# Who makes the low halves of the second block's weight chunks: VectorE between its scan steps instead of GpSimd between its tables

**Profile.** How to read it: one execution, slowest core, us unless ns; L and a number is a source line. 1 busy time by engine, 2 the same in 40 slices (tenths; PEclk the granted TensorE clock), 3 DMA queues, 4 the chain that set the end, 5 groups by cost and what they waited for, 6 DMA issues and landing times.

```text
span 3634.7 us, 54641 instructions
## 1 busy us (share of the span) xinstructions
PE 3372.9 (93%) x23312; PEld 2260.2 (62%) x23312; DVE 1771.5 (49%) x2916; ACT 975.5 (27%) x1825; POOL 460.3 (13%) x807
## 2 busy tenths in 40 slices
PE   7989998898999998999999979888898999999999
PEld 5778877873444435877877733322345755678887
DVE  4677367742000014688886431111347688644543
ACT  3522252222100103466664021100136311320000
POOL 1133113300110100000000000000030577000000
PEclk7999999999999998999999989999998999999999
DMA  6332333158999993122212669999830222331331
GB/s 260 102 97 58 120 128 99 45 216 306 396 398 402 383 372 119 70 82 76 77 59 71 208 241 421 421 421 421 301 91 4 70 64 62 89 122 52 122 105 58
DMA packets 327010, 655.15 MB, mean 180 GB/s; under 512 B 75504, under 2 KB 254704, under 8 KB 268016
## 3 DMA queue, kind: packets, MB, share of 16 engines
q1 hardware_dynamic: 314064, 627.40, 46.9%
q0 software_dynamic: 7200, 18.35, 1.7%
q10 hardware_dynamic: 5504, 5.90, 0.5%
HBM read 622.23 MB, written 29.36 MB: 179 GB/s over the span
## 4 chain that ended last, share of the span: by engine, by line
PE 70%; DVE 12%; DMA 11%; ACT 4%; issue 2%; POOL 1%; SPq 1%; DVEq 0%; ACTq 0%; POOLq 0%
PE ps L2239 12%; PE ps L1914 11%; DMA arena<-moe_w_down 5%; PE ps L1924 5%; PE ps L1509 4%; PE ps L1504 4%; PE ps L1500 4%; PE ps L2443 2%; PE ps L2440 2%; PE ps L2451 2%; DMA arena<-moe_w_up 2%; PE ps L1841 2%; DVE arena L4064 2%; ACT arena L2999 1%; PE ps L2177 1%
## 5 line engine op out<-in xcount | busy, mean ns | idle before, releaser
L1914 PE MATMUL ps<-arena 128*64 128x512 f32 x1560 | 364.0, 603 | 33.4 <-DMA arena<-moe_w_down 12.3
L1914 PE MATMUL ps<-deep,arena 128*64 128x512 f32 x1512 | 350.1, 600 | 21.9 <-DMA deep<-moe_w_up 8.4
L1500 PE MATMUL ps<-h_second,w_rest 128*128 128x512 f32 (+1 forms) x1088 | 360.2, 348 | 1.8 <-DVE h_second L3328 1.5
L3755 DVE SCALAR_TENSOR_TENSOR arena<-arena,ps 128x512 f32<-128x512 f32 (+1 forms) x48 | 30.2, 656 | 593.8 <-PE ps L1914 593.8
L1914 PEld LDWEIGHTS ps<-arena 128*64 128x64 f32 x1560 | 105.2, 137 | 258.8 <-issue 193.7
L1914 PEld LDWEIGHTS ps<-deep,arena 128*64 128x64 f32 x1512 | 102.2, 137 | 234.1 <-issue 186.9
L1500 PEld LDWEIGHTS ps<-h_second,w_rest 128*128 128x128 f32 x1088 | 206.3, 190 | 29.8 <-DVE h_second L3328 3.7
L1504 PE MATMUL ps<-h_first,w_rest 128*128 128x512 f32 (+1 forms) x576 | 204.0, 370 | 2.1 <-DVE arena L3271 1.5
L4064 DVE TENSOR_TENSOR arena<-arena,ps 128x512 f32<-128x512 f32 x86 | 58.4, 686 | 255.6 <-ACT arena L3243 140.1
L2654 ACT ACTIVATE w_rest<-arena 128x1024 fp32r<-128x1024 f32 (+1 forms) x88 | 124.8, 1440 | 101.2 <-DMA arena<-w_in 75.2
L1233 POOL TENSOR_TENSOR w_rest<-arena,w_rest 128x1024 fp32r<-128x1024 f32 (+1 forms) x38 | 109.7, 2912 | 253.2 <-DVE h_rest L4064 160.3
(11 more groups left out here) (592 smaller groups left out, 7045.6 us busy)
## 6 DMA issues: line engine op xcount, KB each, us to landing
deep<-moe_w_up SPq DMA_DIRECT2D x74, 1024.0 KB, 11.9
arena<-moe_w_gate SPq DMA_DIRECT2D x71, 1024.0 KB, 13.8
arena<-moe_w_down SPq DMA_DIRECT2D x70, 1024.0 KB, 13.3
deep<-moe_w_down SPq DMA_DIRECT2D x58, 1024.0 KB, 9.1
deep<-moe_w_gate SPq DMA_DIRECT2D x57, 1024.0 KB, 9.6
arena<-moe_w_up SPq DMA_DIRECT2D x54, 1024.0 KB, 10.2
arena<-ada_w SPq DMA_DIRECT2D x48, 1024.0 KB, 7.1
arena<-w_in SPq DMA_DIRECT2D x44, 512.0 KB, 4.0
```

Source lines behind the costliest of these rows:

```text
L1500: rests = lambda k: pe.matmul(out, wh[:, k, cols_], hT_lo[k][:, x], start=False, stop=(tail_from is not None and k == KD - 1))
L1914: mm = pe.matmul(out if len(w.shape) == 2 else out.rearrange("p (g c) -> p g c", c=CW), x, w_, **flags)
```

**Starting point.**

- time, median of 3: 3640.44 us (3638.47 to 3643.44)
- profiled execution: 3636.54 us, span 3634.7 us
- TensorE busy: 3372.9 us (93%)
- VectorE busy: 1771.5 us (49%)
- ScalarE busy: 975.5 us (27%)
- GpSimd busy: 460.3 us (13%)

**Computes.**

```python
h = rms_norm_2(x, mix_norm_g[i])
(u, c_b, c_c, c_x, q, k_c, ..., nsa_gates, mix_gates) = split_projection(h @ w_in[i])
y_ssm = s5_mixer(u, ...)      # complex scan over the tokens, 32 groups of 64 states
y_conv = short_conv_mixer(c_x, c_b, c_c, conv_w[i], conv_w_out[i])
y_attn = nsa_mixer(q, k_c, ...)
gates = jax.nn.sigmoid(mix_gates...).reshape(bsz, seq, MIX_BRANCHES, D_MODEL)
mixed = gates[:, :, 0] * y_ssm + gates[:, :, 1] * y_conv + gates[:, :, 2] * y_attn
x = x + mixed @ w_out[i]
```

**Patch.** All 32 rests of `bu`, `cc`, `cx`, `cb` and the gates' `mg` move from GpSimd to VectorE; GpSimd makes the eight tables and nothing else here. VectorE makes six rests ahead of the branches, and the others after the first scan step of a unit, each time those of the next unit (in unit 0 also that of its own last chunk, `cb`). The semaphore on which TensorE waits for a rest follows from the lists. Leads, loads, steps and units stay.

```diff
-POOL_RESTS = [x for x in SPLITS if x in FIRST_GIN or x[0] == "gz" or x[0] == "gout" and x[2] == 0 or x in BRANCH + GATES]
+POOL_RESTS = [x for x in SPLITS if x in FIRST_GIN or x[0] == "gz" or x[0] == "gout" and x[2] == 0]
...
-            def gate_rests(m):
-
-                for x in (1, 2):
-                    chunk_rest(("mg", x, m))
-
-            tables(0)
-            tables(1)
-            pool.wait_ge(s.h_rest, MIX_H2 + KD)
-            for item in BRANCH:
-                chunk_rest(item)
-            tables(2)
-            gate_rests(0)
-            tables(3)
-            gate_rests(1)
-            gate_rests(2)
-            tables(4)
-            gate_rests(3)
-            tables(5)
-            gate_rests(4)
-            tables(6)
-            gate_rests(5)
-            gate_rests(6)
-            tables(7)
-            gate_rests(7)
+            for b in range(NST // 2):
+                tables(b)
...
                     tt(tile_of(h2_lo, k), h2[:, k, :], mix_hi[k][:, :].bitcast(F32), ALU.subtract, s.h_rest)
+                for item in BRANCH[0:6]:
+                    chunk_rest(item)
                 v.do(dve.memset(zpad[:, 0:2], 0.0))
...
                     s5_step(STEP_AT[u, 0])
+                    if u == 0:
+                        chunk_rest(BRANCH[6])
+                    for item in [(x, u + 1) for x in ("cc", "cx", "cb")] if u < 3 else [("mg", x, u - 3) for x in (1, 2)] if u + 1 < UNITS else ():
+                        chunk_rest(item)
                     if u < 4:
                         conv_unit(u)
```

**Effect.** New time over old: 1.0028, so close to no change.

The kernel became slower: 3649.62 us (3646.11 to 3652.38) against 3640.44 us, ratio 1.0028 with a 95% interval of 1.0019 to 1.0037, so 9.2 us more. The forecast of 3635.5 us lay on the wrong side, and the time lies outside its range.

A forecast was written before the change was run, and what follows sets the result against it. TensorE in the convolution units, VectorE and TensorE in turns in the gate units, were taken to bound the stretch. 9 us gained less 4 us lost gave 5 us net and 3635.5 us, range 3628 to 3643.

The forecast's parts named there:

- VectorE's work falls, since 26 rests of 1.16 us are cheaper than the slowdown that GpSimd's rests cause: Stretch from 2853 to 3124 us: 30 us of rests come to VectorE, 39 us of slowdown go, some 9 us gained.
- The wait of 7.7 us for GpSimd goes: One gate chunk: TensorE's 7.7 us wait for a rest behind a GpSimd table goes, within the 9 us gained.
- Seven gate units shrink from 161 to 152 us, as TensorE needs 150 us and VectorE 144: Gate units, 2937 to 3098 us: seven take 152 instead of 161 us, 9 us gained, the 7.7 us wait included.
- The last chunk of unit 0 costs 4 us, in a part that TensorE bounds: Unit 0: the last chunk's rest now follows the first step, done near 2871.2, wanted at 2867.14: 4 us lost.
- The strongest way to the other side, about 3646 us: Every unit: rests delay what follows by 1.16 to 2.3 us, ending near 3646 us; 0.09 for slower by over 0.2%.

**Why the prediction was wrong.**

The kernel became 9.2 us slower (ratio 1.0028, 1.0019 to 1.0037), and 5 us faster was forecast. **The main cause is the place of the rests in VectorE's order: four of them stand behind a scan step while TensorE already waits for them.** With the same rests on the same engine, but that of the last chunk of unit 0 (the first convolution unit) made ahead of the first scan step and that of each unit's first gate chunk made in the middle of a step, the kernel took 3629.96 us instead of 3649.62 us: 18.9 us less, each taken against the kernel before as timed beside it.

- *VectorE's work falls, since 26 rests of 1.16 us are cheaper than the slowdown that GpSimd's rests cause.* Right. It was put at 30 us in and 39 us out; measured were 31.5 us in and 42.0 us out, 10.5 us less work in the stretch of the change.

- *The wait of 7.7 us for GpSimd goes.* Right, but the same pass then waited three times for VectorE in the gate units, 4.30, 4.70 and 3.97 us.

- *Seven gate units shrink from 161 to 152 us, as TensorE needs 150 us and VectorE 144.* This is the step that failed. The whole gate part, all eight gate units from the first one's scan step on, went from 184.5 to 190.0 us. The sum compared two totals of work and took the larger, with 2 us for waiting. It did not follow one rest through the order: in a unit that follows one with two steps, VectorE comes to the rest after two steps, and TensorE wants it when its own earlier work is done, some 4 us sooner. TensorE then owes VectorE 11 us of products before the next step's input, during which VectorE idled 8.32, 8.62 and 8.07 us. Each two units took about 50 us, with neither engine full. Seen from TensorE, the waits that were to go did go (7.7 us for GpSimd, and 5.2 us for a scan step that ran beside GpSimd's rests), but 13.0 us of waits for VectorE's rests took their place: its idle time in the gate part went from 15.2 to 17.7 us, and its busy time for the same work from 169.4 to 172.2 us. With the first gate chunk's rest inside the step, before the turning back, the idle times were 2.68, 3.40 and 2.55 us, and the gate part took 175.8 us: 8.7 us less than before. That is near the 9 us that had been forecast, but it took another order to get it; what the order of this change took away was missed.

- *The last chunk of unit 0 costs 4 us, in a part that TensorE bounds.* The wait was right, 3.98 us, but the part grew by 6.3 us, from 79.4 to 85.7. The mis-sized term is the price of a wait: the seven products after it took 3.35 us, where seven such took 1.75 us without a wait before them. Together with a second wait of 0.24 us that makes 5.8 of the 6.3 us. The granted clock over the 4 us behind the wait was 0.57 on average, so part of it ran at 1.2 GHz, the lower of its two levels, and 1.00 in the stretches before and after. The Trainium skill, "TensorE: Matmul & The Clock Gate", section "HAM oscillation — how this bites in real kernels", states that TensorE comes back with a throttled clock after gaps of idle time; the trace agrees, with the 0.57 here and 0.52 after the wait of 4.30 us. With that chunk's rest ahead of the step, the convolution part took 80.0 us.

- *The strongest way to the other side, about 3646 us: the rests hold up the step or the gate product behind them in every unit.* The side was right, and near in time, but not the mechanism. It was not VectorE that ran late behind the rests by 1.16 to 2.3 us in every unit; TensorE ran late behind the step that stood ahead of a rest, in every second unit.

The rival that VectorE's added load slowed the kernel fell with the run that moved the waited-for rests earlier on VectorE: VectorE was busy for 1769.0 us of the span there and 1767.0 us in the changed kernel, and the time was still 18.9 us less. A second run agrees: with seven of the 26 rests on GpSimd (the last chunk of unit 0, and the gate chunks that TensorE waited for with their neighbours) the kernel took 3634.80 us. A third shows that the loss of the convolution part stands by itself, and that the gate part loses only with its rests on VectorE in this order: with the gate rests back on GpSimd and the convolution rests on VectorE, the convolution part took 86.5 us, as after the change, and the gate part 185.2 us, as before it; the whole took 3643.82 us.

Left open: why the rows behind the stretch took some 2 us more in the profile of the changed kernel. The programs are the same there, and no run looked at it. The split of the time between the two parts also rests on one trace of each kernel; the parts of the three further runs agree with it.

**What to carry to other kernels.**

When work moves onto an engine that takes turns with another, don't stop at the two sums of work: follow one result through both orders, over a whole period of the pattern, and ask when its reader wants it and what the writer does just then. Small work that another engine waits for belongs ahead of, or inside, the long piece, not behind it; here that alone was worth some 19 us with nothing else changed. And a wait of TensorE can cost more than its length when the granted clock is lower behind it: here 1.6 us on top of 3.98 us.

**What the runs showed of the hardware.**

Beside GpSimd's rests VectorE was slower only in some instructions, and not by a fixed amount. In the kernel before, VectorE's 128x512 operations with both inputs in SBUF had a mean of 918 ns and a longest of 2893 ns, and the same ones with one input in PSUM stayed between 678 and 693 ns:

```profile
L4064 DVE TENSOR_TENSOR arena<-arena x136: 677/692/2893, 2862.4 to 3123.2; 128x512 f32<-128x512 f32 x136
L4064 DVE TENSOR_TENSOR arena<-ps,arena x64: 678/681/693, 2859.9 to 3113.5; 128x512 f32<-128x512 f32 x64
```

With only the tables left on GpSimd the longest of the first kind took 1235 ns:

```profile
L4042 DVE TENSOR_TENSOR arena<-arena x129: 683/691/1235, 2861.4 to 3123.9; 128x512 f32<-128x512 f32 x129
```

So what weighed here is the rests. Their length may be the reason, but no run varied it alone: a rest of 128x1024 held GpSimd for 2666 ns on average, the tables' pieces of 128x256 and less had means under 1 us, and one piece of 128x510 in each table took 1714 ns. VectorE's operations with a single SBUF tensor (and a scalar for each partition) shrank too when the rests left GpSimd, TENSOR_SCALAR from 1160 to 486 ns. The Trainium skill, "GPSIMD Engine Reference", section "1. Specifications", says that GpSimd shares its SBUF interfaces with VectorE and names, among others, VectorE's instructions with two SBUF inputs. The trace agrees, with the 918 and 683 ns means above.
